# The last two weight blocks of the first down projection, taken tile by tile

**Trace summary.** How to read it: one execution, slowest core, us unless ns; L and a number is a source line. 1 busy time by engine, 2 the same in 40 slices (tenths; PEclk the granted TensorE clock), 3 DMA queues, 4 the chain that set the end, 5 groups by cost and what they waited for, 6 DMA issues and landing times. The chain is left out here.

```text
span 1212.0 us, 22180 instructions
## 1 busy us (share of the span) xinstructions
PE 1195.4 (99%) x8532; PEld 1054.8 (87%) x8532; DVE 686.7 (57%) x1204; ACT 644.2 (53%) x1098; POOL 675.0 (56%) x404
## 2 busy tenths in 40 slices
PE   9999999999999999999999999999999999999997
PEld 7877887999999988887777888888799999998885
DVE  4556628866666640027678855554986656572105
ACT  4167825767777751225544356453677676773211
POOL 4343353878787643535743347464387777754441
PEclk9999999999999999999999999999999999999999
DMA  7332041433333242232244243123242424224231
GB/s 246 111 139 71 2 167 47 135 103 107 104 106 105 78 151 87 104 104 69 88 122 123 72 138 97 27 71 104 74 125 83 130 81 130 79 96 148 71 104 69
DMA packets 148972, 123.30 MB, mean 102 GB/s; under 512 B 20866, under 2 KB 123460, under 8 KB 148868
## 3 DMA queue, kind: packets, MB, share of 16 engines
q1 hardware_dynamic: 141124, 118.57, 31.4%
q10 hardware_dynamic: 7744, 3.32, 1.1%
HBM read 117.93 MB, written 3.70 MB: 100 GB/s over the span
## 5 line engine op out<-in xcount | busy, mean ns | idle before, releaser
L859 POOL TENSOR_TENSOR w_lo<-w_raw,w_hi 128x1024 fp32r<-128x1024 f32 (+1 forms) x120 | 279.2, 2348 | 335.5 <-ACT w_hi L1037 311.0
L1037 ACT ACTIVATE w_hi<-w_raw 128x1024 fp32r<-128x1024 f32 (+1 forms) x120 | 117.1, 1022 | 189.6 <-issue 140.9
L942 POOL TENSOR_TENSOR w_lo<-w_raw,w_hi 128x512 fp32r<-128x512 f32 x120 | 157.2, 1332 | 48.3 <-ACT w_hi L1069 39.9
L2375 PE MATMUL bank<-x_hi,w_hi 128*128 128x256 f32 x640 | 181.5, 284 | 2.2 <-DVE x_lo L1640 1.2
L2377 PE MATMUL bank<-x_hi,w_lo 128*128 128x256 f32 x640 | 181.1, 283 | 0.0
L2376 PE MATMUL bank<-x_lo,w_hi 128*128 128x256 f32 x640 | 181.1, 283 | 0.0
L2151 PE MATMUL bank<-w_hi,x_hi 128*128 128x512 f32 (+1 forms) x380 | 148.0, 389 | 2.0 <-ACT g_v L1284 1.4
L1593 DVE SCALAR_TENSOR_TENSOR x_tm<-x_tm,bank 128x512 f32<-128x512 f32 x32 | 22.0, 688 | 223.2 <-PE bank L2153 215.7
L2152 PE MATMUL bank<-w_lo,x_hi 128*128 128x512 f32 (+1 forms) x380 | 144.7, 381 | 0.0
L942 POOL TENSOR_TENSOR w_lo<-w_sum,w_hi 128x512 fp32r<-128x512 f32 x80 | 113.1, 1425 | 46.1 <-ACT w_hi L1069 46.0
L2153 PE MATMUL bank<-w_hi,h_lo 128*128 128x512 f32 x352 | 136.9, 389 | 0.0
(11 more groups left out here) (357 smaller groups left out, 2663.2 us busy)
## 6 DMA issues: line engine op xcount, KB each, us to landing
w_raw<-ffn_w_gate_dram SPq DMA_DIRECT2D x80, 256.0 KB, 3.4
w_raw<-ffn_w_up_dram SPq DMA_DIRECT2D x80, 256.0 KB, 3.0
w_raw<-ffn_w_down_dram SPq DMA_DIRECT2D x20, 1024.0 KB, 5.0
w_raw<-od_w_in_dram SPq DMA_DIRECT2D x16, 1024.0 KB, 5.6
w_raw<-ev_w_in_dram SPq DMA_DIRECT2D x8, 1024.0 KB, 6.2
w_raw<-ev_w_out_dram SPq DMA_DIRECT2D x4, 1024.0 KB, 5.0
w_raw<-od_w_out_dram SPq DMA_DIRECT2D x4, 1024.0 KB, 5.0
x_fm<-x_fm_dram SPq DMA_DIRECT2D x8, 256.0 KB, 6.4
```

Of the source, the lines that this page charges most:

```text
L859: pool.tensor_tensor(w_lo[:, w_slot(b), c], w_raw[:, b % 2, c], w_hi[:, w_slot(b), c].bitcast(F32), ALU.subtract).then_inc(w_lo_ready, 1)
L942: pool.tensor_tensor(lo, operand_in(layer, o), hi.bitcast(F32), ALU.subtract).then_inc(s["op_lo_pool"], 1)
L1037: act.activation(w_hi[:, w_slot(i), c], w_raw[:, i % 2, c], ACT.Copy).then_inc(w_hi_ready, 1)
L2375: pe.matmul(ps, w[0], x[0], start=start, stop=False, skip_group_check=True)
```

**Timings so far.**

- median of three runs: 1214.39 us (1213.37 to 1214.42)
- the profiled execution's own time: 1214.19 us, span 1212.0 us
- TensorE matmul busy: 1195.4 us, 99%
- VectorE, ScalarE, GpSimd busy: 686.7, 644.2, 675.0 us
- mean granted TensorE clock: 0.998 of full speed

**Reference program.**

```python
def _swiglu(x, w_gate, w_up, w_down):
    return (jax.nn.silu(x @ w_gate) * (x @ w_up)) @ w_down

for layer in range(DEPTH):
    # layer 0: gated linear attention and sliding-window attention; layer 1: gated DeltaNet
    mix = _even_mixer(...) if layer % 2 == 0 else _odd_mixer(...)
    x = _layer_norm(ALPHA * x + mix, ln1_g[layer], ln1_b[layer])
    x = _layer_norm(ALPHA * x + _swiglu(x, ffn_w_gate[layer], ffn_w_up[layer], ffn_w_down[layer]),
                    ln2_g[layer], ln2_b[layer])
```

**Change tried.** The second half of the first layer's down projection also takes the path that the second layer's takes. Its last two weight blocks, here called A and B, go in the order A for tiles 0 and 1, B for tiles 0 and 1, then A and B for tile 2, then A and B for tile 3. The signal that A is used up, which the old loop gave with A's last matmul, is given with A's last matmul in the new order, that of tile 3.

```diff
@@ -2273,6 +2273,8 @@
                                   weights(bb, kk, 0, width), k0 + kk == 0, k0 + kk == kt - 1)
                     if bb == b + 1:
                         done(ins, (*name, t))
+                    elif t == NT - 1:
+                        ins.then_inc(w_used, 1)
 
             def no_wait(k):
                 pass
@@ -2384,7 +2386,7 @@
                     pe.wait_ge(s["h_lo_ready"], layer * KF + k + 1)
                 for half in range(2):
                     tm_group(("down", layer, half), have, hcols, KF, in_turn=half == 1,
-                             pair_last=(layer, half) == (1, 1))
+                             pair_last=half == 1)
```

**Outcome.** Change in run time: +0.65%.

The changed kernel takes 1221.76 us (median of 4 runs, 1221.25 to 1222.15), against 1214.09 us before (also 4 runs): 7.67 us more, a ratio of 1.0065 with a 95% interval of 1.0052 to 1.0077. It is slower, and by more than forecast: the time lies just above the top of the range, 1221.6 us.

The account below looks back on a forecast made before the run. TensorE, busy for 99% of the span, was taken as the bound, so idle time at the seam adds to the end. The late release's 4.8 us, with nothing gained from earlier tiles, gave 1219.2 us, range 1217.4 to 1221.6.

Parts of the forecast that it names:

- the release and what hangs on it: At the layer seam: A released 8.16 us later, delaying ScalarE's split, the first root and tile 0's normalisation; loss 4.8 us.
- the earlier tiles bring nothing: In the down projection: tiles 0 to 2 finish earlier, tile 3 at the same time, with no time gained.
- from there its chain runs back to back, 6.75 us: On VectorE: first to last normalisation takes 6.75 us, because tile 2's addition stands behind tile 0's normalisation.
- a clock that falls in the gap: On TensorE at the layer seam: a clock falling while it idles could add one or two us.

**Why the prediction was half right: the cause held, two sizes did not.**

**The main cause.** The change made the kernel 7.67 us slower because the weight place of the next-to-last down block is released 8.16 us later, and ScalarE has the split that waits for that place in front of the layer norm's square roots. VectorE then stands at tile 0's normalisation until the first root comes, with the other tiles behind it, and TensorE idles at the seam between the layers. With the old order of matmuls kept and the release moved 0.7 us later still than in the changed kernel, the kernel took 1222.82 us against 1214.08; with the new order and the late release kept and two roots moved ahead of the split, 1215.11 us.

**Right: the release and what hangs on it.** The prediction put the split 8.16 us later and tile 0's normalisation 4.8 us later. Measured against the last matmul of the down projection, the split came 8.16 us and the normalisation 4.90 us later.

**Right: the earlier tiles bring nothing.** The prediction held that tiles finished earlier would only wait. Tiles 0 and 1 were added by 533.4 us and were not normalised before 544.78, when the root was there. Tile 2 was added only at 547.57, because its addition stands behind tile 0's normalisation in VectorE's program order.

**Wrong: "from there its chain runs back to back, 6.75 us".** The chain is VectorE's work from the first tile's normalisation to the last one's, and the prediction took its length over from the kernel before. It took 8.44 us. The split delayed by the release also delays GpSimd's subtraction of the low part, which starts when ScalarE has written the high part. Before, it ran from 534.23 to 538.99 us, ahead of the first normalisation at 540.20; now it ran from 542.06 to 546.74, and the first normalising instruction, started at 544.78, took 2.25 us instead of 0.54. With that subtraction all but left out, the two normalising instructions of tile 0 took 1.00 us instead of 2.70, the chain 6.74 us and the kernel 1219.86. This term of the sum was short by 1.69 us: the prediction moved the release and its two followers on ScalarE and VectorE, and forgot the third engine that moves along. The Trainium skill has the rule, in "SBUF — State Buffer", section "Who interferes with whom": VectorE's `tensor_scalar` can run in a mode that takes the port pair shared with GpSimd, and whichever comes second waits for the other's whole instruction. The traces agree as far as they go: 2.25 us beside GpSimd's subtraction, 0.54 us without it, and in all four traces where the two meet, VectorE's instruction ends about 0.3 us after GpSimd's (547.03 against 546.74 us in the changed kernel). Which mode it runs in, no trace shows.

**Wrong: the clock left out of the sum.** The prediction named a clock that falls in the gap, at one or two us, and put it at nothing in the forecast of 1219.2 us. It fell: after TensorE had idled 3.5 us, run six transposes and waited 0.34 us more, the granted clock went from 1.00 to 0.50 of full speed at about 548.4 us. The 25 of 32 transposes that were left began at 551.13 us and ran at that clock until about 555.2 us, and the first matmul of the next projection (`conv`) came 3.17 us after the last normalisation instead of 2.05, which is 1.12 us. With matmuls whose results nobody uses in the two long waits (3.5 and 2.4 us), the clock stayed at 1.00 and the distance was 2.06 us. The Trainium skill, "TensorE: Matmul & The Clock Gate", section "What's actually happening", says that an idle array is clocked at 1.2 GHz and a busy one at 2.4; the two levels are those of this trace.

4.90 + 1.69 + 1.12 = 7.71 us, against 7.67 measured. The forecast of 1219.2 us held the first of the three, and its range, up to 1221.6 us, ended 0.16 us below the result.

**Open.** What the 1.0 us is that is left with the two roots moved ahead of the split (ratio 0.9999 to 1.0019). In that trace the seam, from the last matmul of the down projection to the first of `conv`, is 6.51 us against 5.51 before, and GpSimd's subtraction meets the normalisation of tile 2, which took 2.19 us instead of 1.00, a loss of that size. This arrangement wasn't run without the subtraction, so that cause is argued and not shown.

**What to carry to other kernels.**

When a reordering moves the last use of a buffer, follow the release to the instruction that waits for it, and then to everything behind that instruction in its engine's program order: a wait for a buffer, put ahead of small operations that others need, holds them all. Follow the delayed work to the other engines too, GpSimd's included, and look at what runs there at the new time. Where the sum shows TensorE idle for several microseconds, and a trace of the kernel shows the clock fall in such a gap, the clock belongs into the sum and not only into the range.

**What the hardware showed unexpectedly.**

GpSimd's subtraction does not slow all of VectorE's work alike. In the run with two roots moved ahead of the split, several instructions of VectorE fell into the same 4.71 us of GpSimd. The 512-column `tensor_scalar` from SBUF to SBUF took 1.73 us there instead of 0.54, while an addition of 512 columns with one operand from a PSUM bank took its usual 0.69 us, and the statistics of 512 columns theirs.

The fallen clock outlasted the wait ahead of it. In the changed kernel most transposes (25 of the 32) were held back by the next wait, for the addition of the last tile, whose bank they need. They began at 551.13 us, 2.7 us after the clock had fallen, and took 4.92 us; before, the same 25 took 1.20 and 2.22 us, with waits of 0.21 and 0.38 us, at a clock of 1.00. With GpSimd's subtraction all but left out, the clock fell too, at about 547.1 us, though TensorE's longest wait until then was 1.82 us and the one it stood in had lasted 0.7 us.
